# A hybrid streaming encoder step on eight cores: ScalarE converts weight units one step ahead of TensorE's product instead of two

## The chip, the cores and the metric

The kernel runs on the 8 cores of one Trainium2 chip. Each core has a TensorE (PE in the profile: matrix products), a VectorE (DVE), a ScalarE (ACT), a GpSimd (POOL) and a SyncE (SP, which here only issues DMAs), and each engine works through its own instructions in the order in which they are written, waiting on semaphores where another engine's result is needed. The metric is the time in microseconds (us) of one execution on the slowest core.

## What is computed

One layer on 1024 prompt frames and 64 sample frames of 2048 channels, shortened:

```python
h = rmsnorm(x, norm_g)
xa, za, v, bg, cg, zb, ga, gb = split(h @ w_in)         # 2048 x 10240
ya = pool_mixer(xa, state, w_mix) * silu(za)            # trailing means over 2/4/8/16 frames
yb = bg * causal_conv3(cg * v) * silu(zb)
merged = sigmoid(ga + b_a) * (ya @ w_proj_pool) + sigmoid(gb + b_b) * (yb @ w_proj_conv)
y = rmsnorm(x + merged @ w_out, final_norm_g)
```

The outputs are y for prompt and sample, and the last frames of xa and of cg * v as new states.

## The kernel before

**Tiling.** Each core takes 136 frames (MAIN) and 16 frames ahead of them (HALO), and reads all weights. Channels lie on the partitions, frames on the free axis. A weight unit is 128 output columns over all 2048 input channels, 128 x 2048 numbers of 4 bytes, 1 MB. There are 116 units, and 60 steps of two units each (one small unit for MIX).

**Precision.** Products are made to nearly full precision from parts: ScalarE rounds a unit into `hi` (`weights_hi`, L554), VectorE makes the rest, raw minus hi, as bf16 `lo` (`weights_lo`, L719). The other operand is split the same way. TensorE multiplies `hi` with both parts of the operand (L367), and `lo` with a bf16 operand (L372). The low half of the product is copied from PSUM by ScalarE (`copy_low`, L568) and added to the high half by VectorE (`sum_product`, L729 and L732). Steps ZA 0 and ZB 0 and the MIX steps multiply the raw unit and need no parts ("direct", L361).

**Steps.** Four groups of ZA, ZB, XA, CG, V, MIX, BG (the branches); then eight times GA, GB, AB (gates and projections); then OUT 0 to OUT 7 (the output projection). TensorE takes a step's two hi products, then its two lo products.

**Turns.** ScalarE and VectorE each have a loop over s with a turn per step. In turn s TensorE works on step s; `after` is step s - 1, whose product is finished, and `before` is step s - 2. ScalarE's turn is written so: `copy_low` of `after`; for AB and OUT then `post(after)`; hi of the first unit; `late(before)`; for the other steps `post(after)`; hi of the second unit. Here `post` is what follows a product (SiLU, sigmoid, and for OUT the square of the sum and its scaling, L618 and L622, once VectorE has added the residual), and `late` is what follows one turn later (the convolution's taps, the operands' hi parts, `merged_hi`). VectorE's turn: `post_1` (the sums; for OUT the two residual adds L905 and L907), lo of the first unit, `late`, `post_2` (for OUT the sum of squares, L874), lo of the second unit, `post_3`.

**Which units.** `units_ahead(s, steps)` gives a turn's units. VectorE calls it with 1: in turn s it makes the lo parts of step s + 1. ScalarE calls it with 2: the hi parts of step s + 2. Next to a MIX step one unit goes to the turn before, and for two steps a special case at OUT 1 moves one unit a turn later.

**Places.** Raw units lie in a ring of up to 8 or 9 places, 6 at the end. SP loads a unit when the one that held its place has its lo part (L334 to L336). `hi` and `lo` have four places each; before ScalarE writes a hi part, the hi part four units earlier must have been used by TensorE and by VectorE.

**The end.** TensorE's OUT steps run back to back; `last_out` adds OUT 7 column by column (L916, L919, L922), then come the second norm and four stores.

Of the kernel before, what the change touches and what calls it, by code (L numbers as in the profile page):

```python
# [57 lines left out]
def hybrid_stream_step(nc, x_t, consts_in, w_in, w_mix, w_proj, w_out, y_t, pool_tails_out, conv_tails_out):  # L58
# [32 lines left out]
    def direct(kind, i):  # L91
        return kind == "MIX" or STEP[kind, i] < EARLY
# [5 lines left out]
    def units_ahead(s, steps):  # L98

        def until(step):
            if step >= NS:
                return NU
            more = STEPS[step][0] == "MIX" or (steps == 2 and STEPS[step - 1][0] == "MIX")
            less = steps == 2 and STEPS[step] == ("OUT", 1)
            return UNITS_OF[step][-1] + 1 + more - less
        return [w for w in range(until(s + steps - 1), until(s + steps)) if w in PART]
# [43 lines left out]
    with ExitStack() as ctx:  # L152
# [22 lines left out]
        with nc.sbuf_tensor("in_m", [P, 2 * UNIT_COLS], F32) as in_m:  # L175
# [39 lines left out]

        newton = window[0][:, 0, 0:TOK]
        R_SQUARE, CHUNK = 3, max(n for _, n in X_CHUNKS)
        x_square = f32(lo[:, R_LO - 2:R_LO, :]).rearrange("p r n -> p (r n)")[:, 0:R_SQUARE * CHUNK * TOK] \
            .rearrange("p (b k n) -> p b k n", b=R_SQUARE, k=CHUNK)
# [138 lines left out]
        def _(pe):  # L358
# [92 lines left out]
            def project_branches(s, j):  # L451
                outs = (place("PA", j), ya_op, ya_bf), (place("PB", j), yb_op, yb_bf)
                wait_place("PA", j)
                wait_place("PB", j)
                if j == 0:
                    pe.wait_ge(ya_lo_made, NG)
                    pe.wait_ge(yb_lo_made, NG)
                for c, w in enumerate(UNITS_OF[s]):
                    pe.wait_ge(hi_made, parts_made(w))
                    for b, (out, op, _) in enumerate(outs):  # L460
                        for k in range(KE):
                            m = by_hi(w, out[:, c, :], b * KE + k, op[:, k, :, :], k == 0)
                    m.then_inc(hi_used, 1)
                if j == 0:
                    pe.wait_ge(ya_bf_made, NG)
                    pe.wait_ge(yb_bf_made, NG)
                for c, w in enumerate(UNITS_OF[s]):
                    pe.wait_ge(lo_made, parts_made(w))
                    for b, (out, _, op) in enumerate(outs):
                        for k in range(KE):  # L470
                            m = by_lo(w, out[:, c, :], b * KE + k, op[:, k, :], k == KE - 1)
                    m.then_inc(unit_done, 1)
# [72 lines left out]
        def _(act):  # L545
            def weights_hi(w):
                cols = UNITS[w][1]
                act.wait_ge(raw_landed[SLOT[w]], raw_count(w))
                n = PART[w]
                if n >= R_HI:  # L550

                    act.wait_ge(hi_used, n - R_HI + 1)
                    act.wait_ge(lo_made, n - R_HI + 1)
                nc.scalar.activation(hi[:, n % R_HI, 0:cols], raw(w, 0, cols), ACT.Copy).then_inc(hi_made, 1)  # L554
# [7 lines left out]
            def copy_low(kind, i):  # L562

                n, w = PRODUCT[kind, i], width(kind)
                act.wait_ge(unit_done, units_done(kind, i))
                if n >= 2:
                    act.wait_ge(product_summed, n - 1)
                nc.scalar.activation(low_sum[:, n % 2, :, 0:w], ps[n % R_PS][:, :, w:2 * w], ACT.Copy) \  # L568
                    .then_inc(low_copied, 1)
# [55 lines left out]
            def late(kind, i):  # L625

                c0 = 2 * i
                if kind == "V":

                    act.wait_ge(u_made, i + 1)  # L630
                    for c in range(2):
                        for t in range(TAPS):
                            tap = nc.scalar.activation(taps[t][:, c, :], u[:, c, t:t + U_N - CONV_HALO], ACT.Copy,  # L633
                                                       scale=const("w_conv", t * KE + c0 + c))
                        tap.then_inc(taps_made, 1)
                    tails = u[:, :, SEG_A:SEG_A + CONV_HALO], u[:, :, U_N - CONV_HALO:U_N]
                    for k, t in enumerate(tails):
                        c = nc.scalar.activation(conv_tails[:, c0:c0 + 2, k, :], t, ACT.Copy)
                    c.then_inc(conv_tails_copied, 1)
                if kind == "MIX":  # L640
                    summed = PRODUCT["MIX", i] + 1
                    operand_hi(ya_op[:, c0:c0 + 2, 0, :], ya[:, :, :], product_summed, summed, ya_hi_made)
                    operand_hi(ya_bf[:, c0:c0 + 2, :], ya[:, :, :], product_summed, summed, ya_bf_made)
                if kind == "BG":
                    operand_hi(yb_op[:, c0:c0 + 2, 0, :], bg[:, :, :], yb_made, i + 1, yb_hi_made)
                    operand_hi(yb_bf[:, c0:c0 + 2, :], bg[:, :, :], yb_made, i + 1, yb_bf_made)
                if kind == "AB" and i < NJ - 1:
                    merged_hi(i)

            def last_out():  # L650

                for c in range(2):
                    act.wait_ge(product_summed, PRODUCT["OUT", NJ - 1] + 1 + c)
                    if c == 0:
                        act.wait_ge(res_square_added, NJ - 2)
                    nc.scalar.activation(square[:, c, :], res[:, c, :], ACT.Square).then_inc(res_squared, 1)
                    nc.scalar.activation(yg[:, KD - 2 + c, :], res[:, c, :], ACT.Copy,
                                         scale=const("final_g", KD - 2 + c)).then_inc(res_scaled, 1)
# [25 lines left out]
            for s in range(NS + 1):  # L684
                after = STEPS[s - 1] if s > 0 else None
                before = STEPS[s - 2] if s > 1 else None
                units = units_ahead(s, 2)
                if after == ("OUT", NJ - 1):
                    last_out()
                    break  # L690
                if after:
                    for name in {"AB": ("PA", "PB"), "OUT": ()}.get(after[0], (after[0],)):
                        if name in ("PA", "PB") or not direct(*after):
                            copy_low(name, after[1])
                    if after[0] in ("AB", "OUT"):
                        post(*after)
                for w in units[:1]:
                    weights_hi(w)
                if before:
                    late(*before)  # L700
                if after and after[0] not in ("AB", "OUT"):
                    post(*after)
                for w in units[1:]:
                    weights_hi(w)
                if after == ("AB", NJ - 1):

                    nc.scalar.activation(table_warm[:, :], ones[:, 0:1], ACT.Abs_reciprocal_sqrt)
# [361 lines left out]
```

## Time and profile before

| | |
|---|---|
| three runs | 388.45, 390.07, 418.67 us, median 390.07 |
| profiled execution | 388.31 us, span 386.0 us (slowest of 8 cores, 383.7 to 386.0) |
| TensorE / VectorE / ScalarE busy | 93% / 83% / 72% of the span |
| DMA | 121.68 MB, 315 GB/s over the span, 119.89 MB of it read from HBM |
| hi conversions | 82 from `raw`, 156.6 us, 1914 ns each |
| lo conversions | 82 from `raw`, 186.3 us, 2284 ns each |

The span runs from the first to the last instruction; the time of an execution has some 2 us around it. The profile gives busy time per engine, windows (the same for chosen stretches, with the granted TensorE clock as a share of full speed and the DMA engines' share), waits (how long an engine stood idle, and what ended it), and a timeline. In the timeline a row is a start and a length in us, the engine, the source line, the operation, output and inputs by name, and a count. What stands in brackets is idle time ahead of it, and what released it. Consecutive instructions on one engine overlap by some 80 ns in these rows, so a sequence is read from start to start.

### The profile page before, as it was taken

To read this page: it belongs to the slowest core of one execution; us is meant where nothing else is said; L and a number is where in the kernel's file an instruction comes from. 1 tells how busy PE (TensorE), PEld (TensorE's weight loads), DVE (VectorE), ACT (ScalarE), POOL (GpSimd) and SP (SyncE) were. 2 spreads that over 40 slices of the span, in tenths; PEclk is the share of its full clock that TensorE was granted. 3 is DMA by queue.
4 is the path that set the end of the run, shared out by engine and by line. 5 is a ranking of instruction groups with operands and counts; after the bars stand their busy time and mean duration, and the time that the engine had idled before them with its cause. 6 is when DMAs were issued, how large, how long until landed. Compare 5 with 4: busy or idle time off the path is not lost.

```text
span 386.0 us, 8497 instructions; the slowest of 8 cores (383.7 to 386.0 us)
## 1 busy us (share of the span) xinstructions
PE 358.6 (93%) x3644; PEld 351.2 (91%) x3644; DVE 318.7 (83%) x318; ACT 276.4 (72%) x327; POOL 5.6 (1%) x10
## 2 busy tenths in 40 slices
PE   3899889999999999969999999999989999899992
PEld 2799889999999999969999999998989998799992
DVE  2466598989898998799988887889798888999984
ACT  4168568876887687668887777687777768697841
POOL 4000000000000000000000000000000000000000
PEclk9999989999999999989999999999999999999997
DMA  7999999999999999999999999999999999999803
GB/s 200 332 326 340 314 335 343 333 340 336 344 342 321 335 341 317 336 340 342 344 342 338 331 339 324 340 332 335 342 335 334 339 332 312 301 330 325 304 2 115
DMA packets 18469, 121.68 MB, mean 315 GB/s; under 512 B 2304, under 2 KB 2688, under 8 KB 4096
## 3 DMA queue, kind: packets, MB, share of 16 engines
q1 hardware_dynamic: 18432, 121.15, 94.0%
q8 instruction: 28, 0.46, 0.4%
q14 instruction: 9, 0.07, 0.1%
HBM read 119.89 MB, written 1.25 MB: 314 GB/s over the span
## 4 chain that ended last, share of the span: by engine, by line
DMA 44%; PE 28%; DVE 15%; issue 7%; ACT 4%; SPq 1%; DVEq 0%; ACTq 0%
DMA raw<-w_in_dram 40%; PE ps L367 15%; DVE lo L719 10%; PE ps L372 8%; PE ps L361 5%; DMA raw<-w_out_dram 4%; ACT hi L554 1%; ACT low_sum L568 1%; DVE window L757 1%; DVE xg L998 1%; DVE za L729 0%; SPq L320 0%; DVE mixed L825 0%; ACT window L633 0%; PE ps L390 0%
## 5 line engine op out<-in xcount | busy, mean ns | idle before, releaser
L554 ACT ACTIVATE hi<-raw 128x2048 fp32r<-128x2048 f32 x82 | 156.6, 1914 | 59.8 <-DMA raw<-w_in_dram 42.4
L719 DVE TENSOR_TENSOR lo<-raw,hi 128x2048 bf16<-128x2048 f32 x82 | 186.3, 2284 | 4.2 <-ACT hi L554 4.2
L367 PE MATMUL ps<-x_op,hi 128*128 128x272 f32 (+2 forms) x1216 | 164.2, 292 | 0.0
L367 PEld LDWEIGHTS ps<-x_op,hi 128*128 128x128 f32 x1216 | 156.7, 188 | 0.0
L372 PE MATMUL ps<-x_bf,lo 128*128 128x136 bf16 (+2 forms) x1216 | 82.7, 226 | 10.1 <-DVE lo L719 10.1
L372 PEld LDWEIGHTS ps<-x_bf,lo 128*128 128x128 bf16 x1216 | 74.1, 99 | 14.4 <-DVE lo L719 12.0
L367 PE MATMUL ps<-m_op,hi 128*128 128x272 f32 x256 | 34.5, 291 | 1.7 <-DVE m_op L741 1.7
L367 PEld LDWEIGHTS ps<-m_op,hi 128*128 128x128 f32 x256 | 32.6, 188 | 1.9 <-DVE m_op L741 1.9
L719 DVE TENSOR_TENSOR lo<-in_m,hi 128x2048 bf16<-128x2048 f32 x14 | 32.0, 2284 | 2.4 <-ACT hi L554 2.4
L554 ACT ACTIVATE hi<-in_m 128x2048 fp32r<-128x2048 f32 x14 | 26.7, 1911 | 8.1 <-DMA in_m<-w_in_dram 7.3
L554 ACT ACTIVATE hi<-xg 128x2048 fp32r<-128x2048 f32 x12 | 22.9, 1912 | 10.3 <-DMA xg<-w_in_dram 8.7
L719 DVE TENSOR_TENSOR lo<-xg,hi 128x2048 bf16<-128x2048 f32 x12 | 27.4, 2284 | 0.0
L568 ACT ACTIVATE low_sum<-ps 128x272 f32<-128x272 f32 (+2 forms) x54 | 19.8, 381 | 0.7 <-PE ps L372 0.7
L367 PE MATMUL ps<-ya_op,hi 128*128 128x272 f32 x128 | 19.4, 293 | 0.0
L367 PE MATMUL ps<-yb_op,hi 128*128 128x272 f32 x128 | 18.7, 288 | 0.0
L361 PEld LDWEIGHTS ps<-xg,raw 128*128 128x128 f32 x128 | 16.3, 203 | 2.3 <-DMA raw<-w_in_dram 2.3
L361 PE MATMUL ps<-xg,raw 128*128 128x136 f32 x128 | 16.6, 294 | 1.9 <-DMA raw<-w_in_dram 1.9
L367 PEld LDWEIGHTS ps<-yb_op,hi 128*128 128x128 f32 x128 | 17.1, 188 | 0.0
L367 PEld LDWEIGHTS ps<-ya_op,hi 128*128 128x128 f32 x128 | 17.0, 188 | 0.0
L372 PE MATMUL ps<-m_bf,lo 128*128 128x136 bf16 x256 | 16.9, 223 | 0.0
L372 PEld LDWEIGHTS ps<-m_bf,lo 128*128 128x128 bf16 x256 | 15.1, 98 | 0.6
L729 DVE TENSOR_TENSOR za<-ps,low_sum 128x272 f32<-128x272 f32 x11 | 4.8, 439 | 11.8 <-ACT low_sum L568 11.7
(98 smaller groups left out, 217.6 us busy)
## 6 DMA issues: line engine op xcount, KB each, us to landing
raw<-w_in_dram SPq DMA_DIRECT2D x56, 1024.0 KB, 17.0
raw<-w_out_dram SPq DMA_DIRECT2D x16, 1024.0 KB, 11.6
raw<-w_proj_dram SPq DMA_DIRECT2D x14, 1024.0 KB, 14.1
in_m<-w_in_dram SPq DMA_DIRECT2D x13, 1024.0 KB, 19.2
xg<-w_in_dram SPq DMA_DIRECT2D x11, 1024.0 KB, 16.4
x<-x_t_dram SPq DMA_DIRECT2D x4, 304.0 KB, 5.2
raw<-w_mix_dram SPq DMA_DIRECT2D x4, 256.0 KB, 18.8
in_m<-w_proj_dram SPq DMA_DIRECT2D x1, 1024.0 KB, 16.5
```

The costliest lines, as they stand in the source:

```text
L361: return nc.tensor.matmul(out[:, 0:op.shape[1]], raw(n, k * P, (k + 1) * P), op, start=first, stop=last)
L367: return nc.tensor.matmul(out[:, 0:2 * w].rearrange("p (h n) -> p h n", h=2), hi[:, PART[n] % R_HI, k * P:(k + 1) * P], op, start=first, s ...
L372: return nc.tensor.matmul(out[:, 0:op.shape[1]], lo[:, PART[n] % R_LO, k * P:(k + 1) * P], op, start=first, stop=last)
L554: nc.scalar.activation(hi[:, n % R_HI, 0:cols], raw(w, 0, cols), ACT.Copy).then_inc(hi_made, 1)
L568: nc.scalar.activation(low_sum[:, n % 2, :, 0:w], ps[n % R_PS][:, :, w:2 * w], ACT.Copy) \
L719: nc.vector.tensor_tensor(lo[:, n % R_LO, 0:cols], raw(w, 0, cols), f32(hi[:, n % R_HI, 0:cols]), ALU.subtract).then_inc(lo_made, 1)
L729: nc.vector.tensor_tensor(dst, high, low, ALU.add).then_inc(product_summed, 1)
L757: nc.vector.tensor_tensor(dst[:, :, m:XE_N], src[:, :, m:XE_N], src[:, :, m - half:XE_N - half], ALU.add).then_inc(window_step, 1)
L998: nc.vector.tensor_tensor(own, own, r, ALU.mult).then_inc(y_made, 1)
```

## The change

In ScalarE's loop one argument changes. All else stays, VectorE's call with 1 included.

```diff
             for s in range(NS + 1):
                 after = STEPS[s - 1] if s > 0 else None
                 before = STEPS[s - 2] if s > 1 else None
-                units = units_ahead(s, 2)
+                units = units_ahead(s, 1)
                 if after == ("OUT", NJ - 1):
```

In turn s ScalarE now makes the hi parts of step s + 1, the same units of which VectorE makes the lo parts in that turn. The special case at OUT 1, which holds for two steps only, falls away. The instructions on every engine stay the same in number and shape, and the other engines' orders stay as they were.

Two places in ScalarE's order, and one in VectorE's. First ScalarE in the output stage, from the end of the turn after AB 7 on. In these rows hi<-raw is a hi conversion, L618 and L622 are post(OUT 0), and raw_landed0 to 5 tell which of the ring's six places a unit lies in: OUT 1 lies in 4 and 5, OUT 2 in 0 and 1, OUT 3 in 2 and 3. Before:

```order
L554 ACTIVATE hi<-raw 128x2048 [waits lo_made,hi_used,raw_landed5]
L554 ACTIVATE hi<-raw 128x2048 [waits lo_made,hi_used,raw_landed0]
L554 ACTIVATE hi<-raw 128x2048 [waits lo_made,hi_used,raw_landed1]
L707 ACT_TABLE_LOAD
L707 ACTIVATE table_warm<-ones 128x1
L618 ACTIVATE zb_silu<-ya 128x272 [waits product_summed]
L622 ACTIVATE xg<-ya,consts 128x136 [waits lo_made]
L622 ACTIVATE xg<-ya,consts 128x136
L554 ACTIVATE hi<-raw 128x2048 [waits lo_made,hi_used,raw_landed2]
L554 ACTIVATE hi<-raw 128x2048 [waits lo_made,hi_used,raw_landed3]
```

And with the change:

```order
L554 ACTIVATE hi<-raw 128x2048 [waits lo_made,hi_used,raw_landed4]
L554 ACTIVATE hi<-raw 128x2048 [waits lo_made,hi_used,raw_landed5]
L707 ACT_TABLE_LOAD
L707 ACTIVATE table_warm<-ones 128x1
L618 ACTIVATE zb_silu<-ya 128x272 [waits product_summed]
L622 ACTIVATE xg<-ya,consts 128x136 [waits lo_made]
L622 ACTIVATE xg<-ya,consts 128x136
L554 ACTIVATE hi<-raw 128x2048 [waits lo_made,hi_used,raw_landed0]
L554 ACTIVATE hi<-raw 128x2048 [waits lo_made,hi_used,raw_landed1]
```

The pattern is the same, post and then two hi conversions. But before, OUT 2's were ahead of post(OUT 0) and OUT 3's behind it; now OUT 2's stand behind it, and so on through the stage.

VectorE in the same stage, which is the same before and after: L905 and L907 add the residual, L719 makes a lo part, L874 adds the squares. The rows begin with the adds of OUT 1:

```order
L905 TENSOR_TENSOR ya<-ps,x 128x272 [waits unit_done,res_scaled]
L907 TENSOR_TENSOR ya<-ps,ya 128x272 [waits residual_added]
L719 TENSOR_TENSOR lo<-raw,hi 128x2048 [waits unit_done,hi_made]
L874 TENSOR_TENSOR zb_silu<-zb_silu,zb 128x272 [waits res_squared]
L719 TENSOR_TENSOR lo<-raw,hi 128x2048 [waits unit_done,hi_made]
L905 TENSOR_TENSOR ya<-ps,x 128x272 [waits unit_done,res_scaled]
L907 TENSOR_TENSOR ya<-ps,ya 128x272 [waits residual_added]
L719 TENSOR_TENSOR lo<-raw,hi 128x2048 [waits unit_done,hi_made]
```

Here nothing moves; but the lo parts of such a turn now belong to the units whose hi parts ScalarE makes in the same turn.

Then ScalarE around step XA 3, from the turn after ZA 3. low_sum<-ps is copy_low; the one with 128x304 is that of XA 3. Before:

```order
L554 ACTIVATE hi<-raw 128x2048 [waits lo_made,hi_used,raw_landed2]
L603 ACTIVATE zb_silu<-zb 128x272 [waits product_summed]
L554 ACTIVATE hi<-raw 128x2048 [waits lo_made,hi_used,raw_landed3]
L568 ACTIVATE low_sum<-ps 128x304 [waits product_summed,unit_done]
L554 ACTIVATE hi<-raw 128x2048 [waits lo_made,hi_used,raw_landed5]
L591 ACTIVATE pool_tails<-xe 128x2x15 [waits xe_made]
L591 ACTIVATE pool_tails<-xe 128x2x15
L568 ACTIVATE low_sum<-ps 128x2x138 [waits product_summed,unit_done]
L554 ACTIVATE hi<-in_m 128x2048 [waits lo_made,hi_used,raw_landed6]
L554 ACTIVATE hi<-in_m 128x2048 [waits lo_made,hi_used,raw_landed7]
```

And with the change:

```order
L554 ACTIVATE hi<-raw 128x2048 [waits lo_made,hi_used,raw_landed0]
L603 ACTIVATE zb_silu<-zb 128x272 [waits product_summed]
L554 ACTIVATE hi<-raw 128x2048 [waits lo_made,hi_used,raw_landed1]
L568 ACTIVATE low_sum<-ps 128x304 [waits product_summed,unit_done]
L554 ACTIVATE hi<-raw 128x2048 [waits lo_made,hi_used,raw_landed2]
L591 ACTIVATE pool_tails<-xe 128x2x15 [waits xe_made]
L591 ACTIVATE pool_tails<-xe 128x2x15
L554 ACTIVATE hi<-raw 128x2048 [waits lo_made,hi_used,raw_landed3]
L568 ACTIVATE low_sum<-ps 128x2x138 [waits product_summed,unit_done]
```

Before, the copy of XA 3 stood behind V 3's second unit (place 3) and ahead of BG 3's first (place 5; place 4 has MIX 3's, which needs no parts). Now it stands behind CG 3's second unit (place 1) and ahead of V 3's first (place 2).

## Rows read from the trace of the kernel before

**Rows 1.** The page, busy time of each engine (share of the span), instructions.
```profile
PE 358.6 (93%) x3644; PEld 351.2 (91%) x3644; DVE 318.7 (83%) x318; ACT 276.4 (72%) x327; POOL 5.6 (1%) x10
```

**Rows 2.** Windows: stretch, busy PE, PEld, DVE, ACT, POOL; clock; DMA share; GB/s.
```profile
140.00:160.00 20.00, 19.80 (x207) 19.33 (x206) 16.62 (x16) 14.66 (x18) 0.00 (x0) 1.00 1.01 322
160.00:180.00 20.00, 16.85 (x165) 16.39 (x163) 18.08 (x22) 14.44 (x20) 0.00 (x0) 0.91 0.99 343
```

**Rows 3.** Timeline, TensorE, two OUT steps: start, length, engine, line, operation.
```profile
341.59 4.25 PE L367 MATMUL ps<-m_op,hi 128*128 128x272 f32 x32
...
347.55 4.25 PE L367 MATMUL ps<-m_op,hi 128*128 128x272 f32 x32
```

**Rows 4.** Waits: who waited for whom, us in total, times, the longest.
```profile
ACT hi L554 <- DMA raw<-w_in_dram: 42.4, 43, 2.2
...
PE ps L372 <- DVE lo L719: 10.8, 11, 2.1
```

**Rows 5.** Timeline around steps XA 3 to V 3; idle time before in brackets.
```profile
155.12 4.37 PE L367 MATMUL ps<-x_op,hi 128*128 128x276 f32 x32
...
159.35 1.91 ACT L554 ACTIVATE hi<-raw 128x2048 fp32r<-128x2048 f32 x1 [1.39 <-DMA raw<-w_in_dram]
161.17 0.41 ACT L568 ACTIVATE low_sum<-ps 128x304 f32<-128x304 f32 x1
...
167.65 1.13 PE L372 MATMUL ps<-x_bf,lo 128*128 128x138 bf16 x16 [2.08 <-DVE lo L719]
```

**Rows 6.** Windows, after the stall of V 3, and in OUT 0.
```profile
170.20:173.40 3.20, 3.20 (x23) 3.20 (x21) 3.20 (x3) 2.11 (x3) 0.00 (x0) 0.50 0.96 346
334.00:338.00 4.00, 3.23 (x27) 3.17 (x28) 3.73 (x3) 4.00 (x4) 0.00 (x0) 1.00 0.95 299
```

**Rows 7.** Timeline: the first hi on ScalarE, and its lo on VectorE.
```profile
25.64 1.91 ACT L554 ACTIVATE hi<-raw 128x2048 fp32r<-128x2048 f32 x1 [1.97 <-DMA raw<-w_in_dram]
...
27.59 2.29 DVE L719 TENSOR_TENSOR lo<-raw,hi 128x2048 bf16<-128x2048 f32 x1 [3.33 <-ACT hi L554]
```

**Rows 8.** Timeline of ScalarE and VectorE from OUT 0's landing on.
```profile
324.83 1.91 ACT L554 ACTIVATE hi<-raw 128x2048 fp32r<-128x2048 f32 x1 [0.17 <-DMA raw<-w_out_dram]
...
329.16 0.69 ACT L609 ACTIVATE v<-v,consts 128x136 f32<-128x136 f32 x2
...
334.46 5.50 ACT L554 ACTIVATE hi<-raw 128x2048 fp32r<-128x2048 f32 x3
...
327.42 4.48 DVE L719 TENSOR_TENSOR lo<-raw,hi 128x2048 bf16<-128x2048 f32 x2
...
334.63 4.49 DVE L719 TENSOR_TENSOR lo<-raw,hi 128x2048 bf16<-128x2048 f32 x2
```

**Rows 9.** Timeline of ScalarE in an OUT turn.
```profile
341.39 0.41 ACT L618 ACTIVATE zb_silu<-ya 128x272 f32<-128x272 f32 x1
...
342.31 3.70 ACT L554 ACTIVATE hi<-raw 128x2048 fp32r<-128x2048 f32 x2
```

**Rows 10.** Timeline of VectorE and ScalarE, from OUT 6's sums on.
```profile
372.82 0.43 DVE L905 TENSOR_TENSOR ya<-ps,x 128x272 f32<-128x272 f32 x1
...
373.76 0.43 ACT L618 ACTIVATE zb<-ya 128x272 f32<-128x272 f32 x1 [3.39 <-DVE ya L907]
...
375.49 0.30 DVE L922 TENSOR_TENSOR ya<-ps,ya 128x136 f32<-128x136 f32 x1
...
377.71 0.30 DVE L922 TENSOR_TENSOR ya<-ps,ya 128x136 f32<-128x136 f32 x1 [0.40 <-PE ps L372]
```

**Rows 11.** Timeline of VectorE in an OUT turn.
```profile
344.26 0.43 DVE L905 TENSOR_TENSOR ya<-ps,x 128x272 f32<-128x272 f32 x1
...
345.09 2.28 DVE L719 TENSOR_TENSOR lo<-raw,hi 128x2048 bf16<-128x2048 f32 x1
347.29 0.43 DVE L874 TENSOR_TENSOR zb_silu<-zb_silu,zb 128x272 f32<-128x272 f32 x1
347.64 2.28 DVE L719 TENSOR_TENSOR lo<-raw,hi 128x2048 bf16<-128x2048 f32 x1
```

## Prediction

> **What bounds the kernel now.** Read the busy times first: TensorE works for 358.6 us of 386.0, VectorE for 318.7, ScalarE for 276.4 [rows 1]. That names TensorE, but only as a mean over stages. The windows show a second bound: in all fifteen stretches of 20 us from 20 to 320 us the DMA engines are busy throughout (share 0.99 to 1.01), and they move between 322 and 343 GB/s [rows 2]. A unit of weights is 1 MB (2048 columns x 128 partitions x 4 bytes), so at these rates two land every 6.1 to 6.5 us, while TensorE's step of two units takes 5.96 us (341.59 to 347.55) [rows 3]. The two bounds lie close together, and DMA is the slower.
>
> Next, the waits. ScalarE waits 42.4 us, 43 times, for w_in alone; TensorE waits 10.8 us for lo parts [rows 4]. How the first makes the second is seen around step XA 3. TensorE leaves XA 3 at 155.12. The copy of its low halves can only start at 161.17, because ScalarE stands in front of it with the hi part of V 3's second unit, for which it waited until 159.35 and which TensorE does not need for another step. VectorE gets XA 3's sums 6 us late, V 3's lo parts follow them, and TensorE stalls 2.08 us before 167.65 [rows 5]. Soon after it the granted clock is at 1.2 GHz (0.50) for some 3 us [rows 6].
>
> **The change, part by part.** No instruction is added or removed; each hi conversion moves one turn later in ScalarE's stream, no other instruction and no DMA. SP issues a load when the unit that held its place has its lo part, so the queue sees the change only through VectorE.
>
> *Before the output stage: a gain, bounded by DMA.* ScalarE no longer waits in front of a copy for a unit two steps off, so the stalls of rows 5 go. What takes their place is a hand-off inside one turn: hi to lo is 1.95 us from start to start (25.64 to 27.59) [rows 7]. In a GB turn, ScalarE's work is a copy (0.4), hi (1.91), two sigmoids (0.69 [rows 8]), hi (1.91) = 4.9 us, less than 5.96; the second hi part is ready about 5 us into the step, and needed 5.96 + 4.25 / 2 = 8.1 us into it. That cover is 3 us wide. Around BG, with the six taps in ScalarE's turn, I find it used up, and allow TensorE a microsecond of wait per group. It costs nothing at the end, since DMA is then what TensorE waits for: two units in 6.1 us or more against 5.96.
>
> So I let the landings stand where they are, and price the gain at the last point that they bind, the end of the lo part of OUT 0's second unit (call it E). Before, that is 327.42 + 4.48 = 331.90, though the unit's hi part began at 324.83 [rows 8]. With the change, lo follows hi at once: 324.83 + 1.95 + 2.28 = 329.06. **Gain 2.84 us.** Below nothing if VectorE is late there too (0); above it if DMA brings the unit earlier (a rival, below).
>
> *The output stage: a loss.* Here the order in ScalarE's turn decides. For AB and OUT, what follows a product (post) stands ahead of both hi conversions, and post(OUT j) waits for VectorE's residual adds. Two steps ahead, this hurt nothing: the hi part that VectorE wanted was from the turn before. One step ahead, the turn is a single chain through both engines. What stands in the queue behind the waiting hi is the lo on VectorE, the second lo, the next adds, and TensorE's next step. Its links, start to start:
> - two adds until ScalarE may go: 372.82 to 373.76 = 0.94 [rows 10]
> - square and two scalings: 341.39 to 342.31 = 0.92 [rows 9]
> - hi until lo may start: 1.95 [rows 7]
> - lo, sum of squares, lo: 345.09 to 347.29 to 347.64 = 2.20 + 0.35, and 2.20 again [rows 11]
>
> Sum 8.56 us per OUT step, against 5.58 of pure VectorE work before (from L905 at 344.26 to 347.64 + 2.20 = 349.84, where the next one starts [rows 11]) and 5.96 on TensorE. TensorE will stand idle 2.6 us in each step. The second hi part (5.50 / 3 = 1.83 behind the first [rows 8]) lies under the first lo, at no cost; and the units have landed, since two per 8.56 us is less than DMA gives.
>
> Now VectorE's time line, from E to the end:
> - E to L905 of OUT 0. After: the AB 7 sums, gates, merge and merged_hi bring the first hi at E + 2.56 (334.46 against 331.90 [rows 8]); + 1.95 + two lo of 2.20 = 8.91. Before it was 334.63 + 4.40 - 331.90 = 7.13, hi being there. **+1.78.**
> - L905 of OUT 0 to that of OUT 1 (no sum of squares). After: 0.94 + 0.92 + 1.95 + 4.40 = 8.21; before, from 339.03 (= 334.63 + 4.40) to 344.26, 5.23. **+2.98.**
> - Five more turns, those that make the units of OUT 3 to OUT 7. After: 5 x 8.56 = 42.80; before: 372.82 - 344.26 = 28.56 [rows 10, 11]. **+14.24.**
> - L905 of OUT 6 to the last sum of OUT 7. Before: 378.01 - 372.82 = 5.19, with two waits for TensorE's last unit. After, TensorE has finished OUT 7 by then (it started 4.8 us before that L905, and needs 6.2), so the second column's three adds follow the first's (which end at 375.79) at once, 0.97: 3.94. **-1.25** [rows 10].
>
> **The sum**: -2.84 + 1.78 + 2.98 + 14.24 - 1.25 = +14.91 us. The profiled execution took 388.31 us for a span of 386.0, so 403.2 us. The median of the runs shown, 390.07, is of three with one at 418.67; the other two are at 388.45 and 390.07, so the sum stands 0.1 to 1.8 us under them.
>
> **Rivals.**
> *A: DMA is not the bound* (not slower by more than 2%). If it speeds up once places come free earlier, TensorE gets back all its lo waits, 10.8 us [rows 4], in place of 2.84: 403.2 - 8.0 = 395.2, and 393.6 with a stretch at 1.2 GHz saved, 3.2 us at half speed, 1.6 lost. For it: the 343 GB/s of one stretch, held from 20 to 320 us, would bring 3% more. Against it: share 0.99 to 1.01 at any rate. It decides once E comes 9.9 us earlier than now, where 17.75 of loss is down to 7.8 (2%). The Trainium skill (HBM Reference, Specifications) puts a core's share at about 358 GB/s with both cores of a pair streaming; by that the loads would be 4% faster than the best stretch here, DMA would not bind, and the time would be rival A's. No stretch of this trace reaches it.
> *B: no gain in front.* If the hand-offs around BG and XA cost TensorE what the waits did, or VectorE (18.1 of 20 us busy in [rows 2]) falls behind, E stays at 331.9: 406.0. A second microsecond per group gives 409.
> *C: the clock falls in the output stage.* With 2.6 us idle in each step, TensorE could run at 1.2 GHz there, 11.9 us a step: 6 x (11.9 - 8.56) = 20 us more, 423. The trace shows the half clock only for about 3 us after that stall [rows 5, 6]; one such stretch in a step costs 1.6 us and lies inside the 2.6 of idle. The Trainium skill (TensorE: Matmul & The Clock Gate, Part 1) says that "the default state is throttled, and activity releases the throttle", which speaks for C; the rows show both, a clock at 0.50 after the stall and at 1.00 from 334 to 338, where TensorE is idle 0.8 of 4 us [rows 6].
> *D: the output stage overlaps after all*, that is, ScalarE has its hi part before the adds. In its stream it stands behind them in every OUT turn, so I give this little: then -2.84, 385.5.
>
> **How the numbers follow.** My forecast (400 to 405) 0.68; A and cases half-way to it (393 to 400) 0.15; B (405 to 410) 0.11; C 0.03; D 0.03. The predicted time is the forecast's, 403.2. From 398 to 409 lie the forecast, a third of A's and most of B's, 0.68 + 0.05 + 0.09 = 0.82; that is the range. What can be told from no change is about 2%, that is 7.8 us or a time over 396.1: slower, all but D and half of A, 0.89; same 0.10; faster 0.01.
>
> **What would show it.** In the changed profile: ScalarE's waits for w_in fall, and its copy of XA 3's low halves starts within 2 us of the step's end; V 3's 2.08 us stall is gone; OUT 0 starts 2 to 4 us earlier; from OUT 2 on L905 repeats every 8.5 us instead of 5.6, with a wait of nearly 2.9 us of lo on hi in each turn, some 17 us in all, and TensorE waiting about 2.6 us for hi six times. If L905 repeats at under 7 us, the chain is wrong; if OUT 0 starts where it did, or over 8 us earlier, the bound in front is.

## The result, and the profile after

| | before | after |
|---|---|---|
| median, us | 389.28 (388.45 to 418.67) | 402.88 (402.53 to 403.13) |
| profiled execution / its span, us | 388.31 / 386.0 | 402.53 / 400.6 |

The changed kernel is slower: ratio 1.0359, 95% interval 1.0332 to 1.0386. Executions in which the cores of a die were held back (418.67 is one) are left out of this and every ratio below.

The page of the changed kernel, busy times, against [rows 1]:

```profile
PE 365.2 (91%) x3644; PEld 354.6 (89%) x3644; DVE 320.5 (80%) x318; ACT 276.3 (69%) x327; POOL 5.6 (1%) x10
```

Every engine has the same instructions and a smaller share of the span. Little of the loss is in the busy times (TensorE's 6.6 us more are partly a lower clock, below), so the waits come next (us in total, times, longest), against [rows 4]:

```profile
DVE lo L719 <- ACT hi L554: 58.5, 51, 5.0
ACT hi L554 <- DMA raw<-w_in_dram: 27.4, 28, 3.6
ACT zb L618 <- DVE ya L907: 23.2, 6, 3.9
PE ps L367 <- ACT hi L554: 16.5, 19, 2.4
```

ScalarE's wait for w_in fell from 42.4 to 27.4, and TensorE's wait for lo parts, 10.8 us before, is gone. In their place VectorE waits for hi parts, ScalarE for the residual adds, and TensorE for hi parts. That is a ring, and the timeline shows it turning. VectorE and ScalarE, from OUT 0's second unit to OUT 2's sums, then OUT 6's and the last of OUT 7, against [rows 8, 9, 11]:

```profile
324.83 1.92 ACT L554 ACTIVATE hi<-raw 128x2048 fp32r<-128x2048 f32 x1 [0.59 <-DMA raw<-w_out_dram]
...
326.78 2.29 DVE L719 TENSOR_TENSOR lo<-raw,hi 128x2048 bf16<-128x2048 f32 x1 [0.81 <-ACT hi L554]
...
337.97 0.43 DVE L905 TENSOR_TENSOR ya<-ps,x 128x272 f32<-128x272 f32 x1
...
338.92 0.43 ACT L618 ACTIVATE zb_silu<-ya 128x272 f32<-128x272 f32 x1 [2.07 <-DVE ya L907]
...
339.85 3.70 ACT L554 ACTIVATE hi<-raw 128x2048 fp32r<-128x2048 f32 x2
...
341.77 4.49 DVE L719 TENSOR_TENSOR lo<-raw,hi 128x2048 bf16<-128x2048 f32 x2 [2.89 <-ACT hi L554]
346.18 0.43 DVE L905 TENSOR_TENSOR ya<-ps,x 128x272 f32<-128x272 f32 x1
...
349.98 2.29 DVE L719 TENSOR_TENSOR lo<-raw,hi 128x2048 bf16<-128x2048 f32 x1 [2.89 <-ACT hi L554]
...
354.75 0.43 DVE L905 TENSOR_TENSOR ya<-ps,x 128x272 f32<-128x272 f32 x1
...
389.01 0.43 DVE L905 TENSOR_TENSOR ya<-ps,x 128x272 f32<-128x272 f32 x1
...
392.55 0.30 DVE L922 TENSOR_TENSOR ya<-ps,ya 128x136 f32<-128x136 f32 x1
```

Read it as a circle: adds at 337.97, post at 338.92, hi at 339.85, lo at 341.77, the next adds at 346.18. The unit of the first row began at 324.83 before as well [rows 8]: DMA landed it no earlier. Its lo part ends at 326.78 + 2.29 = 329.07, 2.83 us earlier than before, because it follows its hi part at once. From 346.18 to 389.01, five turns take 42.83 us, 8.57 each.

TensorE in the same stage, parts of OUT 2 to OUT 5:

```profile
341.89 4.26 PE L367 MATMUL ps<-m_op,hi 128*128 128x272 f32 x32 [2.06 <-ACT hi L554]
345.99 2.07 PE L372 MATMUL ps<-m_bf,lo 128*128 128x136 bf16 x32
350.10 4.24 PE L367 MATMUL ps<-m_op,hi 128*128 128x272 f32 x32 [2.04 <-ACT hi L554]
...
358.66 5.78 PE L367 MATMUL ps<-m_op,hi 128*128 128x272 f32 x32 [2.42 <-ACT hi L554]
364.28 2.07 PE L372 MATMUL ps<-m_bf,lo 128*128 128x136 bf16 x32
367.23 4.24 PE L367 MATMUL ps<-m_op,hi 128*128 128x272 f32 x32 [0.88 <-ACT hi L554]
```

The 5.78 us are hi products at a lower clock; the wait after them is shorter by as much. The windows (columns as in [rows 2]): the extremes of the fifteen stretches up to 320 us, and the stretch at the lower clock:

```profile
160.00:180.00 20.00, 19.83 (x208) 19.42 (x206) 17.65 (x18) 15.31 (x21) 0.00 (x0) 1.00 1.00 325
180.00:200.00 20.00, 18.01 (x172) 17.67 (x171) 17.88 (x18) 15.52 (x17) 0.00 (x0) 0.91 1.01 343
...
358.80:362.20 3.40, 3.40 (x16) 3.40 (x17) 3.40 (x3) 1.52 (x1) 0.00 (x0) 0.50 0.59 195
```

DMA is as full as before up to 320 us (share 0.99 to 1.01, 325 to 343 GB/s), and no longer in the output stage: 0.59 in this stretch of it.

### The profile page after: what moved, and what is told of

Same layout as the page of the kernel before. It is cut to its first block, busy times and chain, and to the rows that moved or that the text cites. A ratio compares the mean times of both kernels' runs of the same rounds, so it can differ in the third digit from the quotient of the medians.

```text
span 399.9 us, 8497 instructions; the slowest of 8 cores (399.3 to 400.6 us)
## 1 busy us (share of the span) xinstructions
PE 365.3 (91%) x3644; PEld 355.9 (89%) x3644; DVE 320.4 (80%) x318; ACT 277.4 (69%) x327; POOL 5.8 (1%) x10
## 3 DMA queue, kind: packets, MB, share of 16 engines
HBM read 119.89 MB, written 1.25 MB: 303 GB/s over the span
## 4 chain that ended last, share of the span: by engine, by line
DMA 37%; PE 22%; DVE 17%; ACT 12%; issue 11%; SPq 1%; DVEq 0%; ACTq 0%
DMA raw<-w_in_dram 12%; PE ps L367 12%; DVE lo L719 11%; DMA in_m<-w_in_dram 11%; DMA raw<-w_proj_dram 9%; ACT hi L554 9%; PE ps L372 5%; DMA raw<-w_out_dram 4%; PE ps L361 4%; ACT xg L622 1%; ACT window L633 1%; DVE ya L907 1%; DVE ya L905 1%; DVE zb_silu L874 1%; DVE xg L998 0%
## 5 line engine op out<-in xcount | busy, mean ns | idle before, releaser
L719 DVE TENSOR_TENSOR lo<-raw,hi 128x2048 bf16<-128x2048 f32 x82 | 187.3, 2288 | 48.1 <-ACT hi L554 47.6
L367 PE MATMUL ps<-x_op,hi 128*128 128x272 f32 (+2 forms) x1216 | 166.6, 293 | 4.5 <-ACT hi L554 4.5
L372 PE MATMUL ps<-x_bf,lo 128*128 128x136 bf16 (+2 forms) x1216 | 79.7, 224 | 0.0
L372 PEld LDWEIGHTS ps<-x_bf,lo 128*128 128x128 bf16 x1216 | 72.8, 98 | 2.5
L367 PE MATMUL ps<-m_op,hi 128*128 128x272 f32 x256 | 39.3, 316 | 13.2 <-ACT hi L554 11.8
L367 PEld LDWEIGHTS ps<-m_op,hi 128*128 128x128 f32 x256 | 37.1, 213 | 14.7 <-issue 12.5
L719 DVE TENSOR_TENSOR lo<-in_m,hi 128x2048 bf16<-128x2048 f32 x14 | 32.0, 2288 | 6.5 <-ACT hi L554 6.5
L719 DVE TENSOR_TENSOR lo<-xg,hi 128x2048 bf16<-128x2048 f32 x12 | 27.5, 2288 | 4.8 <-ACT hi L554 4.8
L367 PE MATMUL ps<-ya_op,hi 128*128 128x272 f32 x128 | 20.2, 302 | 2.0 <-DVE yb_op L741 2.0
L361 PEld LDWEIGHTS ps<-xg,raw 128*128 128x128 f32 x128 | 17.2, 213 | 1.7 <-DMA raw<-w_in_dram 1.7
L618 ACT ACTIVATE zb<-ya 128x272 f32<-128x272 f32 x6 | 2.6, 430 | 23.3 <-DVE ya L907 23.3
L361 PE MATMUL ps<-xg,raw 128*128 128x136 f32 x128 | 17.5, 303 | 1.3 <-DMA raw<-w_in_dram 1.3
```

The lines of the kernel that those rows point to most:

```text
L361: return nc.tensor.matmul(out[:, 0:op.shape[1]], raw(n, k * P, (k + 1) * P), op, start=first, stop=last)
L367: return nc.tensor.matmul(out[:, 0:2 * w].rearrange("p (h n) -> p h n", h=2), hi[:, PART[n] % R_HI, k * P:(k + 1) * P], op, start=first, s ...
L372: return nc.tensor.matmul(out[:, 0:op.shape[1]], lo[:, PART[n] % R_LO, k * P:(k + 1) * P], op, start=first, stop=last)
L618: nc.scalar.activation(dst[:, :, :], res[:, :, :], ACT.Square).then_inc(res_squared, 1)
L719: nc.vector.tensor_tensor(lo[:, n % R_LO, 0:cols], raw(w, 0, cols), f32(hi[:, n % R_HI, 0:cols]), ALU.subtract).then_inc(lo_made, 1)
```

## The experiments

The theory: the loss is the ring in the output stage, because one step ahead every hi conversion of a turn stands behind a post that waits for VectorE; the front gives a little back, and DMA bounds what. The rivals: the loss comes from the front; the ring is not what sets the turn; DMA is not the bound.

**Hi parts ahead of post (e1).** Still one step ahead, but the order in ScalarE's turn is changed where post waits for VectorE.

```diff
-                    if after[0] in ("AB", "OUT"):
-                        post(*after)
-                for w in units[:1]:
+                for w in units if after and after[0] == "OUT" else units[:1]:
                     weights_hi(w)
+                if after and after[0] in ("AB", "OUT"):
+                    post(*after)
...
-                for w in units[1:]:
+                for w in units[1:] if not after or after[0] != "OUT" else []:
```

> The changed kernel, but in the turns after OUT both hi conversions stand ahead of post, and in the turns after AB the first one does. Theory (the loss is the chain adds - post - hi - lo inside one turn, the gain in front stays as it is): E, the end of OUT 0's second lo part, stays near 329.1, the turns of VectorE in the output stage come back from 8.56 us to between 5.6 and 6.0, and the time is that of the kernel before less the gain of 2.84: 385 to 387 us. Rival (one step is too short a lead for the output stage in whatever order): turns stay above 7.5 us, 397 us or more.

Ratio to the kernel before 1.0059 (1.0026 to 1.0091), with 394.06 to 394.35 us, some 7 us over what was expected. VectorE's timeline on core 3, the slowest:

```profile
332.05 4.69 DVE L719 TENSOR_TENSOR lo<-raw,hi 128x2048 bf16<-128x2048 f32 x2 [0.29 <-ACT hi L554]
...
343.88 0.43 DVE L905 TENSOR_TENSOR ya<-ps,x 128x272 f32<-128x272 f32 x1
...
349.11 0.43 DVE L905 TENSOR_TENSOR ya<-ps,x 128x272 f32<-128x272 f32 x1
...
354.68 0.43 DVE L905 TENSOR_TENSOR ya<-ps,x 128x272 f32<-128x272 f32 x1
```

The turns are 5.23, then 5.57 us, as before the change: the place behind post, not the distance of one step, is what made 8.57. The front gain is missing, E (the end of the lo part of OUT 0's second unit, as in the prediction) being 332.05 + 4.69 = 336.74. The windows of that core say why:

```profile
60.00:160.00 100.00, 100.00 (x927) 99.05 (x926) 82.36 (x87) 70.21 (x93) 0.00 (x0) 0.81 1.00 338
...
240.00:320.00 80.00, 80.00 (x854) 79.19 (x852) 73.80 (x64) 63.26 (x72) 0.00 (x0) 1.00 1.00 334
```

On this chip the granted clock was 0.81 from 25 to 185 us. A step of TensorE then takes 6.77 us (105.08 to 111.85), more than DMA's 6.1 to 6.5, and TensorE is busy without a gap. Where it is the bound, there is no wait for late units to give back. There one step ahead even loses: E lies at 334.98 to 336.74 on e1's eight cores, and at 331.85 to 334.76 on those of e3 (next), whose front is two steps ahead on the same chip. A wait of TensorE for yb_op before AB 0, 2.0 us in e1 and on no core of e3, can account for most of that (2.6 us in the mean).

**One half of the change at a time (e2, e3), on the same chip.** e2 is one step ahead up to the last AB step and two ahead in the output stage; e3 is the other way round.

```diff
 # e2, against the changed kernel
-                units = units_ahead(s, 1)
+                s_out = STEP["OUT", 0]
+                units = units_ahead(s, 1) if s < s_out else units_ahead(s, 2)
+                if s == s_out:
+                    units = units_ahead(s, 1) + [w for w in units if w not in units_ahead(s, 1)]
 # e3, against the kernel before
+                s_out = STEP["OUT", 0]
                 units = units_ahead(s, 2)
+                if s == s_out:
+                    units = [w for w in units if w in UNITS_OF[STEP["OUT", 1]]]
+                if s > s_out:
+                    units = units_ahead(s, 1)
```

> One step ahead up to the turn of AB 7, two steps ahead from the turn after it on (that one makes the hi parts of OUT 1 and OUT 2). Theory: the front's gain alone, less up to 1.8 us because OUT 1's hi parts still come only after merged_hi: 386 to 388 us, E near 329.1. Rival (the front gains nothing by itself): 388.5 us or more, and E at 331 to 332.

> Two steps ahead up to the turn of AB 7, one step ahead from the turn of OUT 1 on. Theory: the output stage's loss alone, 5 or 6 turns of 8.56 us, and no gain in front: 404 to 407 us. Rival (gain and loss depend on each other, the front's stalls being part of the loss): about 403 us, as with the change.

e3: 406.65 us, ratio 1.0383 (1.0345 to 1.0421). This half alone costs 14.8 us against 391.87, as much as the whole change. VectorE's timeline on core 4, the slowest (L905 of the kernel before stands at L910 here):

```profile
341.88 0.43 DVE L910 TENSOR_TENSOR ya<-ps,x 128x272 f32<-128x272 f32 x1
...
345.69 4.49 DVE L724 TENSOR_TENSOR lo<-raw,hi 128x2048 bf16<-128x2048 f32 x2 [2.89 <-ACT hi L554]
350.10 0.43 DVE L910 TENSOR_TENSOR ya<-ps,x 128x272 f32<-128x272 f32 x1
...
353.90 2.29 DVE L724 TENSOR_TENSOR lo<-raw,hi 128x2048 bf16<-128x2048 f32 x1 [2.89 <-ACT hi L554]
...
358.66 0.43 DVE L910 TENSOR_TENSOR ya<-ps,x 128x272 f32<-128x272 f32 x1
```

The same 8.22 and 8.56, and the same 2.89. Of e2 one execution counts, 393.79 us, too few for a ratio. It lies over the expected 386 to 388, on the rival's side: at this clock the front gains nothing (E is 334.70 on core 7). The turns there were 5.23 and 5.58 us. So the output stage carries the loss of 14 us; the front, at 0.81, costs some 2 us of its own (e1's 394.2, e2's 393.79).

**One link shortened (e4).** This is the changed kernel, still on e1's chip. The two scalings of post move behind both hi parts, so that only the square stands ahead of them. If the ring sets the turn, it shrinks by what was moved; if not, nothing happens.

```diff
-                    for c in range(2):
-                        nc.scalar.activation(yg[:, c0 + c, :], res[:, c, :], ACT.Copy,
-                                             scale=const("final_g", c0 + c)).then_inc(res_scaled, 1)
...
+                if after and after[0] == "OUT":
+                    scale_res(after[1])
```

> The changed kernel, with the two scalings of post(OUT) behind both hi conversions, so that only the square stands between adds and hi. Theory (a chain): the link of 0.92 us falls to 0.33, VectorE's turn from 8.56 to 7.97, six turns: 402.9 - 3.5 = 399.4 us. Rival (the turns are held by something else, TensorE's lower clock or the places of the ring): no change, 402.9 us.

VectorE's timeline, core 0 (L905 at L910 again):

```profile
344.37 0.43 DVE L910 TENSOR_TENSOR ya<-ps,x 128x272 f32<-128x272 f32 x1
...
351.99 0.43 DVE L910 TENSOR_TENSOR ya<-ps,x 128x272 f32<-128x272 f32 x1
...
355.19 2.29 DVE L724 TENSOR_TENSOR lo<-raw,hi 128x2048 bf16<-128x2048 f32 x1 [2.30 <-ACT hi L554]
...
359.96 0.43 DVE L910 TENSOR_TENSOR ya<-ps,x 128x272 f32<-128x272 f32 x1
```

Turns of 7.62 and 7.97, each 0.6 shorter, and so is the wait of lo, 2.30 for 2.89. The ring sets the turn. The expected total of 399.4 us did not come: 406.47 and 406.83, ratio 1.0384 (1.0339 to 1.0429), on a chip whose front ran at 0.81. The changed kernel was not run there. By an estimate from e1 (2.3 us over the kernel before) and e3 (14.8) it would take 409 us or more, and e4 some 2.4 less, of the 3.5 that were expected.

**The same on a chip at full clock (e5, e8).** e5 is e1's kernel again, e8 the kernel before, run beside it for its trace.

> The kernel of e1_hi_first once more: there the granted clock was 0.81 from 23.8 to 185.1 us, and TensorE, not DMA, was the bound in front (ScalarE waited for w_in 3.2 us instead of 27.4). Theory: with the clock at full speed, E is near 329 again and the time 2 to 4 us under the kernel before on the same chip; with the clock at 0.81 in front, nothing is gained there and the time is 1 to 3 us over it. Rival (the order of hi and post costs something itself): over the kernel before at either clock.

> The kernel before, unchanged, for its trace on this chip: at full clock E is at 331 to 332 as in the first trace; with the clock at 0.81 in front, the waits for w_in and the stall of V 3 are smaller than 42.4 and 2.08 us, since TensorE is then the slower one.

e5: 388.97 to 393.61 us against 390.13 to 395.89, ratio 0.9978 (0.9929 to 1.0028). The expected gain of 2 to 4 us is not shown. Its timeline on core 1 (clock 0.992), the fastest of the eight:

```profile
326.77 2.29 DVE L719 TENSOR_TENSOR lo<-raw,hi 128x2048 bf16<-128x2048 f32 x1 [0.90 <-ACT hi L554]
...
341.43 0.43 DVE L905 TENSOR_TENSOR ya<-ps,x 128x272 f32<-128x272 f32 x1
...
344.08 1.92 ACT L554 ACTIVATE hi<-raw 128x2048 fp32r<-128x2048 f32 x1 [1.75 <-DMA raw<-w_out_dram]
345.90 0.41 ACT L618 ACTIVATE zb<-ya 128x272 f32<-128x272 f32 x1
...
346.35 0.44 DVE L874 TENSOR_TENSOR zb_silu<-zb_silu,zb 128x272 f32<-128x272 f32 x1 [1.69 <-ACT zb L618]
...
348.91 0.43 DVE L905 TENSOR_TENSOR ya<-ps,x 128x272 f32<-128x272 f32 x1
```

e8 took 401.08 us, with cores 2 to 5 at 0.92 to 0.96 of the clock; its cores 0, 1, 6 and 7 (0.982 to 0.994) are read here. Core 0:

```profile
328.73 4.48 DVE L719 TENSOR_TENSOR lo<-raw,hi 128x2048 bf16<-128x2048 f32 x2
...
340.35 0.43 DVE L905 TENSOR_TENSOR ya<-ps,x 128x272 f32<-128x272 f32 x1
...
373.47 0.43 DVE L905 TENSOR_TENSOR ya<-ps,x 128x272 f32<-128x272 f32 x1
```

In these rows E is 329.06 in e5 and 333.21 in e8. Over e5's six cores at 0.988 or more it is 329.06 to 331.35, mean 330.3; over e8's four it is 331.90 to 334.66, mean 333.2. So the front gain is there at full clock, 2.8 us, and most of it is then lost in the output stage: the last sums of OUT 7 are 0.6 us apart in the mean. Hi parts that do not wait for post wait for DMA instead (1.75 us at 344.08); post now stands behind them, the sum of squares behind post (1.69), and that turn takes 7.48 us. All units from OUT 0 to OUT 7 must still land, at DMA's rate.

**Half of each unit loaded (e6, e7).** e6 is the kernel before, e7 that of e1, both with half-length loads of every converted unit. The other half of a place keeps what was there, so all engine work stays, and the outputs are not the layer's. What this needs at the start (GpSimd clears four half places) is left out of the edit shown.

```diff
...
-                sp.dma_start(raw(w, 0, cols), source).then_inc(raw_landed[SLOT[w]], 16)
+                cols = cols // 2 if w in PART else cols
+                sp.dma_start(raw(w, 0, cols), source[:, 0:cols]).then_inc(raw_landed[SLOT[w]], 16)
...
```

> The kernel before, with half of each converted unit loaded (1024 of the 2048 numbers of a partition; the other half keeps what was there), so that about half of the DMA traffic is gone and all engine work stays. Theory (in front DMA is the bound, and the waits of two steps ahead are waits for landings): ScalarE's waits for w_in nearly vanish, TensorE's lo waits of 10.8 us go, and the time falls by 11 to 15 us at full clock, to 373 to 378. Rival A (DMA is not the bound): within 3 us of the kernel before.

> The kernel of e1_hi_first (one step ahead, hi ahead of post in the output stage), with half of each converted unit loaded as in e6. Theory (one step ahead gains only because landings are late): no gain is left against e6, but TensorE's waits for hi parts of the turn before stay, some 0.5 us a group and 2 us at AB 0, so 0 to 5 us over e6. Rival (one step ahead is better for ScalarE's order in itself): 2 us or more under e6.

e6: 373.65 us, ratio 0.9527 (0.9419 to 0.9635). e7: 377.2 us, ratio 0.9618 (0.9509 to 0.9727). Each ran twice. Windows of core 0, e6 and then e7:

```profile
95.00:135.00 40.00, 40.00 (x416) 39.54 (x415) 36.92 (x41) 31.68 (x40) 0.00 (x0) 1.00 0.66 176
```

```profile
95.00:135.00 40.00, 39.39 (x403) 38.30 (x402) 34.70 (x38) 30.32 (x38) 0.00 (x0) 1.00 0.62 168
```

Without late landings TensorE does not stop in the kernel before from 55 to 300 us, and the execution is 18 us shorter: DMA was the bound in front. And there one step ahead loses, 3.55 us: TensorE is idle 0.61 us in these 40, and 3.5 us from 55 to 300, of which 2.0 are the wait for yb_op again and 1.5 waits for hi parts (e6 has neither). The gain of one step ahead in front exists only where landings are late.

**Front only, at full clock (e9).** e2's kernel again.

> Repeat of the kernel that converts one step ahead up to the last AB step and two ahead in the output stage; the first look at it gave no ratio. The theory: at full granted clock its OUT 0's second lo part ends 3 to 5 us earlier than in the kernel before (run e5 had it at 329.07 on core 1, where the kernel before run beside it had 334.66), the output turns stay at 5.58 us where the units have landed, and the total is 0 to 4 us under the kernel before, ratio 0.990 to 1.000, less than 2% either way, because the loads end the front gain: an earlier start of the output stage meets units that have not landed. Rival, the front gain is kept to the end: 5 us or more under, ratio 0.987 or less. Rival, the loss comes from the front: over 4 us above the kernel before. At a granted clock of 0.81, as in run e1, all of the front gain is gone and the total is within 2 us of the kernel before or up to 3 above it.

Ratio 0.9951 (0.9903 to 0.9999), less than 2%, as expected. Timeline of core 4 (clock 0.99, the first to end; L905 stands at L908):

```profile
326.51 2.29 DVE L722 TENSOR_TENSOR lo<-raw,hi 128x2048 bf16<-128x2048 f32 x1 [0.55 <-ACT hi L554]
...
337.71 0.44 DVE L908 TENSOR_TENSOR ya<-ps,x 128x272 f32<-128x272 f32 x1
...
349.99 1.91 ACT L554 ACTIVATE hi<-raw 128x2048 fp32r<-128x2048 f32 x1 [1.90 <-DMA raw<-w_out_dram]
...
373.37 0.43 DVE L908 TENSOR_TENSOR ya<-ps,x 128x272 f32<-128x272 f32 x1
```

E is 328.80 here and 328.80 to 331.47 on the four cores at 0.986 or more, mean 330.6: 2.6 us under e8's mean, less than the expected 3 to 5. Then 8.91 us to the first sums (e8: 7.14 on core 0), and from there 34.50 to 35.66 to OUT 6's (e8's four cores: 33.12 to 35.26), with waits for landings (1.90 us at 349.99). At the last sums 0.7 us are left. If it is better than the kernel before, then by at most 1%; a difference from e5 is not shown.

## Why the prediction held, and where it was off

By its own steps:

- **DMA bounds the front.** Right, and shown twice: the changed kernel has it full up to 320 us, at rates no higher than before, and e6 runs 18 us faster with half the weight loads. That decides rival A. The Trainium skill (HBM Reference, Specifications) puts a core's share at about 358 GB/s with both cores of a pair streaming; the fastest of these stretches has 343, so the measured rate is the one to count with.
- **E 2.84 us earlier.** Right: 329.07, predicted 329.06. The landing stayed where it was, and lo followed hi at once. These are the slowest cores of both traces; over all eight the mean went from 330.74 to 328.03, 2.71 earlier. The copy of XA 3's low halves now starts at 154.34, 0.4 us behind the step's end (predicted: within 2), V 3's stall is gone, and OUT 0 starts at 324.71 where it started at 327.61.
- **A microsecond of TensorE wait per group.** Near: 0.4, 0.4 and 1.0 us in the three group periods from 55 to 172. Not foreseen was one wait of 1.99 us for yb_op at AB 0 (187.58), with 3.4 us at 0.51 of the clock behind it. Both lie where DMA is the bound, and E shows no trace of them. The slowest core before has no such wait, but its seven others do (0.2 to 2.3 us). It counts only where DMA is not the bound: there it stays with one step ahead (2.0 us in e1 and e7) and is gone with two (e3 and e6, on all cores).
- **The ring of 8.56 us.** Right in its links: adds to post 0.95, post 0.93, hi to lo 1.92, and 4.77 for lo, sum of squares and lo. The first turn took 8.21, the five after it 42.83 (42.80 predicted). e1, e3 and e4 show cause and place: with hi ahead of post the turn is 5.57, with the output half of the change alone 8.56, with a link shorter 7.97.
- **E to the first sums, and the tail.** 8.90 (8.91 predicted) and 389.01 to 392.85, 3.84 (3.94).
- **TensorE idle 2.6 us, six times.** This is the step that missed: 2.06, 2.04, 2.42, 0.88, 2.41, 0.87. The term took 5.96 us for a step, which is the distance from start to start of two steps back to back, where the first matmuls of one overlap the last of the other. From its start to its end a step is 6.17 long, from 341.89 to 348.06 (6.16 before, from 341.59), which leaves 2.04 of 8.21 and 2.4 of 8.56. And OUT 4 and OUT 6 ran partly at half the clock (0.50, which is 1.2 GHz), 1.5 us longer each. Nothing of it reaches the end, as VectorE and ScalarE set the turn.
- **Rival C, the lower clock,** came in this small form and cost nothing, as its own sentence on a single stretch had it. On core 4 two of six steps fell to 0.50, both after a wait of 2.4 us, and the others, after waits between 0.87 and 2.06, did not. The length of the wait alone does not decide it: on core 2 the hi products of OUT 2 took 5.79 us after a wait of 2.06, and on core 6 those of OUT 4 took 4.24 after one of 2.42. The Trainium skill (TensorE: Matmul & The Clock Gate, Part 1) says that the throttled state is the default. The rows agree in part, as four of core 4's six steps kept the full clock after a wait.
- **Rival B** is out, since E gained. **Rival D** is out for this kernel; its order was made in e1 and e5, and its 385.5 us did not come (e5: 388.97 us at best, at full clock). Its price left out that the output stage's units still have to land.

The sums: E -2.83, +1.77, +2.98, +14.27 and -1.35 make +14.84 for the last sum of OUT 7 (392.85 for 378.01). The stretch behind it and outside the span came out 0.62 shorter, so the execution was 14.22 us longer. The expected gain in front was real and small; the loss (1.77, 2.98 and 14.27, less 1.35) was six times as large.

One point stays open: by the prediction's terms e3 should lose 2.98 + 14.24 - 1.25 = 16.0 us, and lost 14.8. In e3's trace E to the last sum of OUT 7 takes 62.03 us (334.75 to 396.78), 15.92 more than before on the first chip (331.90 to 378.01), so the ring cost there what the terms say. e1, which has no ring, takes 47.27 on e3's chip (336.74 to 384.01), 1.16 more than those 46.11. If the kernel before was as much longer there, 14.8 follows; no trace of it from that chip shows whether it was.

## What to carry to other kernels

When work is handed between two in-order engines, a distance of one step is enough only if nothing ahead of the hand-off in the sender's queue waits for the receiver; walk the ring link by link, and its length is the new period. Before shortening a prefetch, ask which wait it was covering: here two steps covered a ring of 8.56 us in the last stage and cost 3 us in the others, as long as units landed late; where they did not (e1, e7), two steps were the better choice by 2 to 4 us. And an early start of a stage, as in e5 and e9, lasts only until the next unit that has not landed.

## Not expected of the hardware

On one chip the granted clock stood at 0.81 on all cores from about 25 to 185 us, neither of the two levels (1.2 and 2.4 GHz), and then at 1.00 with TensorE as busy as before (e1's windows). It moved the bound of the front from DMA to TensorE, so that the same kernel kept its front gain on one chip and not on the other. The Trainium skill (TensorE: Matmul & The Clock Gate, Part 1) tells of a limiter at 13/16 of the clock, held while the load lasts; the value agrees with the rows, and the holding does not, as e1 has 1.00 from 240 to 320 us with TensorE busy for all 80.
